# The square root of a recurrence's input gate: from ScalarE's Sqrt to a power of one half on GpSimd

**Profiler page.** The page is one execution under the profiler, slowest core; times in us unless marked ns, Lnnn a source line. Parts: engine busy times, 40 slices in busy tenths (PEclk is TensorE's granted clock), DMA queues, the critical chain, the costliest instruction groups (busy, mean ns, idle before and its releaser), DMA issues.

```text
span 3093.8 us, 51530 instructions; the slowest of 8 cores (3077.5 to 3093.8 us)
## 1 busy us (share of the span) xinstructions
PE 2263.1 (73%) x17957; PEld 1315.8 (43%) x18032; DVE 1049.9 (34%) x2116; ACT 1800.5 (58%) x2347; POOL 467.8 (15%) x374
## 2 busy tenths in 40 slices
PE   5469969969969969969979879745555455546298
PEld 5346536636636646645545546412122122212043
DVE  0532142042051051050151140226545654664311
ACT  1525946946937928928929829725655564565211
POOL 1012012011021021021021020012222211221133
PEclk9679989989989989989989989866677677767599
DMA  6821001001001001001001000020000000000577
GB/s 169 276 66 24 2 11 24 2 11 24 2 11 24 2 11 23 2 11 24 2 11 24 3 10 9 1 36 16 2 14 16 11 6 16 16 4 6 104 191 190
DMA packets 98280, 108.50 MB, mean 35 GB/s; under 512 B 54000, under 2 KB 80880, under 8 KB 97520
## 3 DMA queue, kind: packets, MB, share of 16 engines
q0 software_dynamic: 35584, 51.42, 8.0%
q1 hardware_dynamic: 62448, 53.78, 6.2%
HBM read 98.91 MB, written 26.23 MB: 40 GB/s over the span
## 4 chain that ended last, share of the span: by engine, by line
PE 43%; ACT 27%; DVE 12%; issue 11%; DMA 5%; ACTq 1%; DVEq 1%; POOL 0%; another core or an unknown queue 0%; SPq 0%; POOLq 0%
PE ps_s L512 24%; ACT Et L786 21%; PE ps_av L512 16%; PE ps_t L512 2%; ACT L786 2%; ACT A L786 2%; DMA wa<-w_ada 1%; DVE att_b L1058 1%; DMA mt<-mix_d 1%; DVE I L1123 1%; DMA wO<-w_out 1%; ACT xn L800 1%; DVE u L1102 1%; DVE osq L1050 1%; DVE ss_h L1052 1%
## 5 line engine op out<-in xcount | busy, mean ns | idle before, releaser
L786 ACT ACTIVATE Et<-ps_s 128x1024 bf16<-128x1024 f32 (+1 forms) x1184 | 1080.2, 1097 | 42.8 <-PE ps_s L512 40.2
L512 PE MATMUL ps_av<-vh,Et 128*128 128x129 bf16 x9216 | 721.7, 221 | 33.7 <-ACT Et L786 28.3
L512 PEld LDWEIGHTS ps_av<-vh,Et 128*128 128x128 bf16 x9216 | 523.3, 98 | 294.1 <-issue 292.2
L512 PE MATMUL ps_s<-qT,kT 64*128 64x512 bf16 x2304 | 451.4, 380 | 14.1 <-DVE gatt L1014 11.2
L1030 DVE COPY avs<-ps_av 128x387 f32<-128x387 f32 (+2 forms) x128 | 55.7, 487 | 1005.5 <-PE ps_av L512 1003.8
L786 ACT ACT_TABLE_LOAD x133 | 170.6, 1283 | 322.8 <-DVE ss_h L1052 108.8
L512 PE MATMUL ps_av<-hT,wL 128*128 128x512 bf16 x437 | 143.9, 483 | 165.9 <-DVE sg L1183 164.4
L786 ACT ACTIVATE qb<-ps_s 128x512 bf16<-128x512 f32 x96 | 57.3, 597 | 277.6 <-PE ps_s L512 277.6
L512 PE MATMUL ps_s<-hT,wA 128*128 128x512 bf16 x864 | 216.5, 395 | 3.1 <-issue 1.8
L512 PE MATMUL ps_s<-wA,hT 128*128 128x256 bf16 (+2 forms) x2304 | 214.7, 255 | 3.0 <-DVE gatt L1014 3.0
L470 POOL TENSOR_TENSOR M<-A 128x512 f32<-128x512 f32 x112 | 124.9, 1115 | 597.8 <-ACT A L786 597.8
(11 more groups left out here) (138 smaller groups left out, 2555.7 us busy)
## 6 DMA issues: line engine op xcount, KB each, us to landing
xt<-xs SPq DMA_DIRECT2D x32, 512.0 KB, 5.2
wa<-w_ada POOLq DMA_DIRECT2D x12, 1024.0 KB, 6.4
mt<-mix_d SPq DMA_DIRECT2D x20, 512.0 KB, 7.2
wA<-w_att POOLq DMA_DIRECT2D x8, 1024.0 KB, 11.8
xr<-xs SPq DMA_DIRECT2D x16, 512.0 KB, 5.2
y_s<-yt POOLq DMA_DIRECT2D x16, 512.0 KB, 5.9
mix_d<-mixo SPq DMA_DIRECT2D x40, 128.0 KB, 1.7
mix_d<-lru_b SPq DMA_DIRECT2D x40, 128.0 KB, 1.7
```

Of the source, the lines that this page charges most:

```text
L512: return e.matmul(out, lhsT=lhsT, rhs=rhs, start=start, stop=stop, skip_group_check=skip)
L786: return e.activation(out=out, in_=in_, func=func, scale=scale, bias=bias)
```

**Timings so far.**

| | us |
|---|---|
| time, median of 3 runs | 3093.64 (3090.59 to 3094.24) |
| profiled execution: its own time | 3095.37 |
| its span on the slowest core | 3093.8 |
| spans of the eight cores | 3077.5 to 3093.8 |
| PE busy (share of the span) | 2263.1 (73%) |
| ACT busy | 1800.5 (58%) |
| DVE busy | 1049.9 (34%) |
| POOL busy | 467.8 (15%) |

**Computes.**

```python
def lru_coeffs(x, w_r, b_r, w_i, b_i, lam):       # x: convolved input, 8 blocks of 128 channels
    r = sigmoid(einsum('btnc,ncd->btnd', xr, w_r) + b_r)
    i = sigmoid(einsum('btnc,ncd->btnd', xr, w_i) + b_i)
    log_a = -8.0 * r * softplus(-lam)
    a = exp(log_a)
    mult = sqrt(-expm1(2.0 * log_a))               # sqrt(1 - a*a)
    return a, mult * (i * x)

# forward and backward, each with its own gates:
h[t] = a[t] * h[t-1] + b[t]
lru = (h_forward + h_backward) * silu(g_lru)
```

**Modification.** GpSimd keeps its square of A and follows it with two more instructions on the same tile: M = 1 - M, and M = M to the power of one half, against a tile that holds 0.5 everywhere. ScalarE's Sqrt is left out, and VectorE's scaled input waits for the power.

```diff
+    half_t = sb("half_t", [512], F32)
...
                 e.tensor_tensor(Mset[k % NSET], Aset[k % NSET], Aset[k % NSET], ALU.mult).then_inc(s_p_M, 1)
+                e.wait_ge(s_p_M, 2 * k + 1)
+                e.tensor_scalar(Mset[k % NSET], Mset[k % NSET], -1.0, 1.0, ALU.mult, ALU.add).then_inc(s_p_M, 1)
+                e.wait_ge(s_p_M, 2 * k + 2)
+                e.tensor_tensor(Mset[k % NSET], Mset[k % NSET], half_t, ALU.pow).then_inc(s_p_sq, 1)
...
+            e.memset(half_t, 0.5)
             e.memset(xl, 0.0).then_inc(s_p_xl0, 1)
+            e.wait_ge(s_p_xl0, 1)
...
-            def lru_sqrt(j, s):
-                k = NDC * j + s
-                e.wait_ge(s_p_M, k + 1)
-                act(Mset[k % NSET], Mset[k % NSET], AF.Sqrt, -1.0, 1.0).then_inc(s_a_sq, 1)
...
                     if p == 5:
                         lru_gate_tanh(j, 0)
                         lru_gate_tanh(j, 1)
-                    lru_sqrt(j, 2 * p)
-                    lru_sqrt(j, 2 * p + 1)
...
             def scaled_input(j, s):
                 k = NDC * j + s
-                e.wait_ge(s_a_sq, k + 1)
+                e.wait_ge(s_p_sq, k + 1)
                 e.wait_ge(s_v_iu, k + 1)
```

More of the change, by code:

```diff
@@ L328, in build_program @@
         s_v_iu = sem("v_iu")
-        s_a_sq = sem("a_sq")
+        s_p_sq = sem("p_sq")
         s_v_im = sem("v_im")
```

**After the run.** New time over old: 3.910, so slower.

| | before | after |
|---|---|---|
| time, median of 3 runs, us | 3093.64 (3090.59 to 3094.24) | 12076.21 (12071.83 to 12133.72) |
| ratio to before, 95% interval | 1 | 3.910 (3.892 to 3.929) |
| profiled execution, us | 3095.37 | 12071.83 |
| span of the slowest core, us | 3093.8 | 12070.2 |
| POOL busy, us (share) | 467.8 (15%) | 9815.2 (81%) |

The kernel takes 3.9 times as long, and 8930 of the 8976 us between the two spans lie in the recurrence. (The attention, which the change doesn't touch, ends 54 us later on this core, 2079 against 2026 us: TensorE's granted clock in it was 0.89, 0.94 before.

A forecast was written before the change was run, and what follows sets the result against it. GpSimd was taken to bound the recurrence: 14 pieces of 12.7 us plus 14 and 7.4 make 198 us a head, 92 more than before; eight heads add 734 us, giving 3830 us, range 2990 to 4700.

The forecast's parts named there:

- the forecast's price of the power: GpSimd's power in each recurrence piece was put at ten multiplies, 10.4 us, with no profile row for it.
- The direction and the mechanism: Slower by over 0.2% (chance 0.72), as GpSimd sets the recurrence's pace once a piece occupies it over 6.6 to 7 us.
- the upper end of the range: Whole kernel at 4700 us, if GpSimd's power in the recurrence costs eighteen multiplies.
- the lower end: Whole kernel at 2990 us, if GpSimd's power in the recurrence costs under one multiply.
- the best case that was added up: Power about as cheap as a multiply, freed table loads give back 77 us in the recurrence: kernel at 3015 us.
- The sum around the price: Recurrence head: 14 pieces of 12.7 us, plus 14 with no piece ready, plus 7.4 for state sums: 198 us.
- The other side: Cheap power fits GpSimd's pace, freed loads give 77 us, ending at 3015 us; faster by over 0.2% had chance 0.25.
- fit below the present pace: With a power about as cheap as a multiply, GpSimd's 3.4 us a piece would not slow the recurrence.
- half of the loads' time: About half of ScalarE's 19.2 us of table loads a head lies on the chain: 9.6 us a head, 77 in all.
- up to four multiplies: In the recurrence the power on GpSimd would break even at about 4.5 us a piece.

**Why the prediction was wrong.**

**The main cause: the power costs 82.7 us, not 10.4.** The recurrence works 112 pieces of 512 tokens, 14 in each of eight heads, and each piece takes one power. GpSimd's element-wise power takes 159.8 ns for each column of the tile plus 0.8 us, 80 times the 1.03 us of a square of the same size and 57 times the 1.45 us of the multiply that was put in its place. 112 pieces at 82.66 us are 9258 us of GpSimd's time, in a stage that took 873 us before. With a multiply in the power's place and all else of the change kept, the kernel took 3142.5 us in place of 12076: the power alone makes 8934 of the 8983 us lost.

**The step that failed** is the forecast's price of the power, "my estimate is ten multiplies, 10.4 us". It had no row under it, and it was off eightfold; how the engine computes a power, no run shows. The direction and the mechanism held: GpSimd sets the pace when a piece occupies it longer than the other engines need for one, and then a head takes 14 times that and a gap. But the upper end of the range, 4700 us for a power of eighteen multiplies, was no bound from the profile; it was the same guess stretched (and the forecast's own sum gives some 4770 us for it, while the lower end, 2990, lies 25 us below the best case that was added up). An instruction that no row prices, on an engine whose way of computing it no row shows, had to be given a spread of orders of magnitude.

**The sum around the price was nearly right.** With the power on 64 of the 512 columns the instruction took 11.3 us, close to the assumed price, and the kernel 4012.7 us, where the forecast's sum says 3830 for 10.4 us and 14 x 8 x 0.86 = 96 us more for 11.3, that is 3926. The 87 us left are in the part of a head in which no piece can be worked. The forecast took 14 us for it, plus 7.4 for the five sums of the two directions' states that GpSimd makes in a head. It had read GpSimd's squares (of the decay A, into M), which start between 2242.3 and 2335.0 us in a window of 106.7 us, as the 14 pieces of one head; but that window begins with the last pair of one head and ends in the next. In GpSimd's timeline of the kernel before, one head's first and last square and the next head's first are these:

```profile
2174.11 1.03 POOL L470 TENSOR_TENSOR M<-A 128x512 f32<-128x512 f32 x1 [21.87 <-ACT A L786]
2244.57 1.04 POOL L470 TENSOR_TENSOR M<-A 128x512 f32<-128x512 f32 x1
2280.46 1.03 POOL L470 TENSOR_TENSOR M<-A 128x512 f32<-128x512 f32 x1 [21.35 <-ACT A L786]
```

A head's squares take 70.5 us from the first start to the last, some 5.4 us a piece (70.5 / 13), where the forecast let a piece take 6.6 to 7 before GpSimd sets the pace, and the next head's first comes 35.9 us later. With 64 columns the gap from the last power to the next head's first square is 32.2 us, the pieces between take 189.2, and 221.3 us a head times 8, 920 more than eight heads of 106.3, give 4014 where 4012.7 were measured. A window of a period's length isn't a period: the gap must be looked for in it.

**The other side, a gain of 77 us with a power as cheap as a multiply, was wrong as well.** Two halves of it can be told apart. That ScalarE's roots and table loads are worth something is shown: with both gone and GpSimd left with its square only, the kernel took 3035.7 us, 2.0% less than before (1.8 to 2.2%), 61 us where the forecast had 77 by taking half of the loads' time for the share on the chain and none of the roots'; the chain of the kernel before holds 46 us of loads, under a third of their time, and 17 us of roots. That GpSimd's two added instructions "fit below the present pace" is refuted: with a multiply for the power they made the kernel 1.3% slower than before (0.5 to 2.1%), about 100 us worse than without them. The forecast let the power cost up to four multiplies before the change lost; there was no such room: even one multiply was too much.

What those 100 us are made of is shown in part. The mean of VectorE's product of gate and M, the scaled input, rises from 673 ns (GpSimd with one instruction a piece) to 1204 (with three), of the product of gate and convolution from 1081 to 1195, of GpSimd's own square from 1128 to 1269, with the two engines' instructions lying over each other in the timelines. Over 112 pieces the two VectorE products alone take 72 us more, and on the chain of waits through the recurrence they hold some 161 us (12.8% and 4.8% of 916) in place of 92 (7.2% and 4.2% of 806): about 70 of the 100 us. Instructions on either engine get longer, so GpSimd's time isn't added beside VectorE's but partly taken from it. The Trainium skill's page "SBUF — State Buffer", in "Who interferes with whom", states that a VectorE instruction with two SBUF inputs contends with a GpSimd instruction that reads SBUF, as the two share a port; the trace agrees for GpSimd's multiplies, 1.75 us for the scaled input beside them against 0.66 to 0.69 in the kernel with the square alone. How much of the 30 us left is the longer way from the exponential to the scaled input was not separated by a run, and none changed the contention by itself.

**What was to be gained at most.** The 15 table loads and 14 roots of a head were 27 us of ScalarE's time; only 7.6 us of a head were gained by leaving them out (heads of 98.8 us without, 106.3 before), 2% of the kernel. The chain of the kernel before could have told nearly as much, with 64 us of loads and roots on it. That stood against an unknown price paid 112 times.

**What to carry to other kernels.**

Before a transcendental moves to another engine, one instruction of it has to be timed there: a price per column, times the count, against the time in which that engine can hide it. What an engine frees is bounded first (here 2%, with the work left out), and an engine with idle time isn't free to use where it slows a neighbour that is on the path.

When an in-order engine is held by one long instruction, the chain of waits may call it "issue"; busy shares and the timeline of each engine tell what it is.

**What the hardware showed that was not expected.**

- GpSimd's power of float32: 159.8 ns a column plus 0.8 us, the same for 8 to 128 partitions (82.64 to 82.68 us for 512 columns) and, within 0.3%, for a constant base. A square on the same engine took 1.03 us at 512 columns, a multiply of two different tiles 1.26 at least.
- The power slows VectorE only near its beginning. Two products of gate and convolution that begin 2.34 us into a power take 1.28 us together, as they do where GpSimd is idle (1.29 in the kernel before, at 2208.55 us); a pair that begins 1.13 us into a power, at 2461.44 us, takes 2.00, and one that begins 0.85 us into one, at 3513.30 us, 2.28.

```profile
2970.00 82.32 POOL L475 TENSOR_TENSOR M<-M,half_t 128x512 f32<-128x512 f32 x1
2972.34 1.28 DVE L1117 SCALAR_TENSOR_TENSOR I<-I,u 128x512 f32<-128x512 f32 x2
```

- The Trainium skill's "GPSIMD Engine Reference", section "3.1 Elementwise — side-by-side cycle accounting", gives about 2.6 cycles an element for a two-input instruction; at the page's 1.2 GHz an estimate for 512 columns is 1.1 us. The trace agrees roughly for the square, 1.03 us, and for the multiply of two tiles, 1.26 at least; the power, also an instruction with two inputs, takes 82.7 us, some 75 times the estimate.
- TensorE's granted clock fell to 0.52 of full speed over the changed recurrence (0.70 before), close to the lower of its two levels, while TensorE was busy 475 of 9803 us. It cost nothing that the trace shows: within a head TensorE waited, by way of VectorE and ScalarE, for GpSimd, and in the gap between two heads, where the path goes through its matmuls, it was granted 0.92 (3313 to 3341 us; 0.88 in such a gap before, 2251 to 2280 us).
